# Second input projection: the scales and the first tile are prepared in the stage before it, and the second tile is turned between the first tile's products

**Profile.** The page is one execution under the profiler, slowest core; times in us unless marked ns, Lnnn a source line. Parts: engine busy times, 40 slices in busy tenths (PEclk is TensorE's granted clock), DMA queues, the critical chain, the costliest instruction groups (busy, mean ns, idle before and its releaser), DMA issues.

```text
span 3488.1 us, 55863 instructions
## 1 busy us (share of the span) xinstructions
PE 3282.3 (94%) x21814; PEld 2766.8 (79%) x21814; DVE 1812.6 (52%) x4048; ACT 1335.1 (38%) x2935; POOL 976.7 (28%) x997
## 2 busy tenths in 40 slices
PE   8999999998999979799998999849999999999997
PEld 6877888776777758589855678739999999999997
DVE  3332233315888878532228944376555555565643
ACT  5112411115888822233226832214343334333331
POOL 4237422653221114233202224302211211122121
PEclk9999999998999989899999999859999999999999
DMA  6325323435444276332221133336666766666663
GB/s 185 94 85 182 118 82 100 142 106 168 133 135 123 79 265 237 119 122 74 73 94 43 50 110 115 116 105 194 212 206 208 213 204 214 205 206 217 204 209 95
DMA packets 430693, 509.33 MB, mean 146 GB/s; under 512 B 32860, under 2 KB 355260, under 8 KB 428510
## 3 DMA queue, kind: packets, MB, share of 16 engines
q1 hardware_dynamic: 416318, 452.79, 40.0%
q0 software_dynamic: 12928, 52.43, 5.7%
q10 hardware_dynamic: 1184, 0.53, 0.1%
HBM read 404.39 MB, written 101.28 MB: 145 GB/s over the span
## 4 chain that ended last, share of the span: by engine, by line
PE 85%; DVE 9%; DMA 2%; issue 2%; POOL 1%; SPq 1%; ACT 1%; POOLq 0%; DVEq 0%; ACTq 0%
PE bank L171 22%; PE bank L173 22%; PE bank L172 22%; PE bank L1002 3%; PE bank L974 3%; PE bank L985 3%; PE bank L1986 2%; DVE w_s L2285 2%; PE bank L1010 1%; DVE w_s L2298 1%; PE bank L2417 1%; PE bank L2714 1%; DVE hit L2838 1%; PE bank L444 1%; DVE w_st L2289 1%
## 5 line engine op out<-in xcount | busy, mean ns | idle before, releaser
L171 PE MATMUL bank<-w_hi,hT_hi 128*128 128x512 f32 x768 | 312.7, 407 | 4.9 <-DVE w_lo L594 4.4
L173 PE MATMUL bank<-w_hi,hT_lo 128*128 128x512 f32 x768 | 304.3, 396 | 0.0
L172 PE MATMUL bank<-w_lo,hT_hi 128*128 128x512 f32 x768 | 304.1, 396 | 0.0
L1035 ACT ACTIVATE probs<-scores,rows 128x256 f32<-128x256 f32 (+1 forms) x576 | 258.8, 451 | 70.5 <-DVE rows L1076 67.7
L2759 ACT ACTIVATE e_sil<-bank 128x256 f32<-128x256 f32 x128 | 49.0, 383 | 493.2 <-PE bank L173 493.2
L1076 DVE CUSTOM_DVE_ANT_0 scores<-bank,band 128x256 f32<-128x256 f32 (+1 forms) x576 | 176.9, 363 | 39.6 <-PE bank L974 39.2
L2806 DVE TENSOR_TENSOR e_hid<-e_sil,bank 128x256 f32<-128x256 f32 x128 | 53.4, 417 | 266.4 <-ACT e_sil L2759 266.4
L2977 POOL DMA_INDIRECT out<-e_y,idx x32 | 51.1, 1596 | 472.7 <-DVE e_y L2942 467.8
L171 PEld LDWEIGHTS bank<-w_hi,hT_hi 128*128 128x128 f32 x768 | 145.4, 189 | 43.6 <-issue 12.9
L173 PEld LDWEIGHTS bank<-w_hi,hT_lo 128*128 128x128 f32 x768 | 145.3, 189 | 34.0
L2955 POOL CAST e_hh<-e_hid 128x256 fp32r<-128x256 f32 x128 | 53.5, 418 | 422.3 <-DVE e_hid L2806 422.2
(11 more groups left out here) (360 smaller groups left out, 10305.7 us busy)
## 6 DMA issues: line engine op xcount, KB each, us to landing
e_raw<-in_w_gate SPq DMA_DIRECT2D x64, 1024.0 KB, 5.3
e_raw<-in_w_up SPq DMA_DIRECT2D x64, 1024.0 KB, 5.9
e_raw<-in_w_down SPq DMA_DIRECT2D x64, 1024.0 KB, 5.3
w_raw<-in_w_in SPq DMA_DIRECT2D x48, 512.0 KB, 4.1
w_ada<-in_w_ada SPq DMA_DIRECT2D x48, 512.0 KB
s_o<-rows SPq DMA_DIRECT2D x288, 66.0 KB, 1.9
o_in<-s_o SPq DMA_DIRECT2D x48, 396.0 KB, 4.5
s_qkT<-qkT SPq DMA_DIRECT2D x48, 256.0 KB, 2.3
```

What stands on the lines that cost most here:

```text
L171: pe.matmul(out, left.hi, right.hi, start=start, stop=False)
L172: pe.matmul(out, left.hi, right.lo, start=False, stop=False)
L173: return pe.matmul(out, left.lo, right.hi, start=False, stop=stop)
L1035: end = w.e.activation(pr[:, h, lo:], sc[:, h, lo:], ACT.Exp, bias=row[:, P + h:P + h + 1], scale=-1.0, accum_out=row[:, P + 2 + h:P + 3 + h])
```

**Old kernel.**

| what | value |
|---|---|
| median of 3 runs | 3493.62 us |
| lowest and highest | 3493.58 and 3493.77 us |
| the profiled execution | 3489.97 us |
| its span | 3488.1 us |
| TensorE busy | 3282.3 us (94% of the span) |
| VectorE busy | 1812.6 us (52%) |
| ScalarE busy | 1335.1 us (38%) |
| GpSimd busy | 976.7 us (28%) |

**Reference program.**

```python
# end of first_block
mixed = jnp.concatenate([attn_out, conv_out], axis=-1)
y = jnp.einsum('bse,ed->bsd', mixed, w_out)
x = x + rmsnorm(y, norm_post_g)
...
# start of second_block
h = rmsnorm_2(x, norm_mix_g[l]) * (1.0 + sc1) + sh1
proj = jnp.einsum('bsd,de->bse', h, w_in[l])
u_f, q, k, v = jnp.split(proj, split_cols, axis=-1)
q = rmsnorm_2(q.reshape(B, S, N_KV_HEADS, Q_PER_KV, HEAD_DIM), q_norm_g[l])
k = rmsnorm_2(k.reshape(B, S, N_KV_HEADS, HEAD_DIM), k_norm_g[l])
```

**Modification.** A new scope, FirstTile, holds a buffer for tile 0 of x1 and the scales of the projection. In MixOut the seven small loads are issued after tile 3's store, tile 0 of x1 is read back after tile 5's, its squares are summed and its root is taken after tile 9's, and it is scaled in place after tile 10's. Gain and the queries' scale are worked out there too. In MixIn the loads begin with tile 1. ScalarE splits the first piece of the weights, then tile 0, then the other pieces, with the squares of tile 1 between the third and the fourth. TensorE turns tile 1 after the first of tile 0's two products and not ahead of both.

```diff
+class FirstTile:
+
+
+    def __init__(self, core):
+        self.core = core
+        self.stack, sb = core.scope()
+        self.x, self.sums = sb("first_x1", [P, D]), sb("first_sums", [P, 4])
+        self.gain, self.shift, self.sc = sb("gain1", [P, ND]), sb("shift1", [P, ND]), sb("sc1", [P, ND])
+        self.gq, self.gk = sb("gq", [P, 1]), sb("gk", [P, 1])
+
+    def signals(self, s):
+        self.small_in, self.x_in = s.dma("small2_in", 7), s.dma("first_x1_in", 1)
+        self.gain_out = s.take("gain1_out", 2)
+        self.squared, self.rstd, self.xn_out = s.take("first_squared", 2), s.take("first_rstd", 3), s.take("first_xn_out", 1)
+
+    def act_square(self, w, junk):
+        w.wait_ge(self.x_in, 1)
+        for h in range(2):
+            w.e.activation(junk[h][:, :], self.x[:, h * BANK:(h + 1) * BANK], ACT.Square,
+                           accum_out=self.sums[:, h:h + 1]).then_inc(self.squared.h, 1)
+        w.wait_ge(self.squared, 2)
+
+    def act_scale(self, w):
+        w.wait_ge(self.rstd, 3)
+        w.e.activation(self.x[:, :], self.x[:, :], ACT.Copy, scale=self.sums[:, 3:4]).then_inc(self.xn_out.h, 1)
+
+    def dve_gains(self, w):
+        w.wait_ge(self.small_in, 7)
+        w.e.scalar_tensor_tensor(self.gain[:, :], self.sc[:, :], 1.0, self.gain[:, :], ALU.add, ALU.mult).then_inc(self.gain_out.h, 1)
+        w.e.tensor_scalar(self.gq[:, :], self.gq[:, :], -(HD ** -0.5), None, ALU.mult).then_inc(self.gain_out.h, 1)
+
+    def pool_rstd(self, w):
+        s, done = self.sums, self.rstd
+        w.wait_ge(self.squared, 2)
+        w.e.tensor_tensor(s[:, 2:3], s[:, 0:1], s[:, 1:2], ALU.add).then_inc(done.h, 1)
+        w.wait_ge(done, 1)
+        w.e.tensor_scalar(s[:, 3:4], s[:, 2:3], 1.0 / D, EPS, ALU.mult, ALU.add).then_inc(done.h, 1)
+        w.wait_ge(done, 2)
+        w.e.tensor_tensor(s[:, 3:4], s[:, 3:4], self.core.minus_half[:, 0:1], ALU.pow).then_inc(done.h, 1)
+
+    def sp_small(self, w):
+        io = self.core.io
+        w.e.dma_start(self.gain[:, :], io["norm_mix_g_2"][0].rearrange("(k p) -> p k", p=P),
+                      allow_slow_non_contiguous=True).then_inc(self.small_in.h, 16)
+        for part, tile in ((0, self.shift), (1, self.sc)):
+            w.e.dma_start(tile[:, :], self.core.mod_columns(part), allow_slow_non_contiguous=True).then_inc(self.small_in.h, 16)
+        for h in range(2):
+            for tile, g in ((self.gq, "q_norm_g_2"), (self.gk, "k_norm_g_2")):
+                w.e.dma_start(tile[h * HD:(h + 1) * HD, :], io[g][0].unsqueeze(1),
+                              allow_slow_non_contiguous=True).then_inc(self.small_in.h, 16)
+
+    def sp_x(self, w):
+        w.e.dma_start(self.x[:, :], self.core.s_x1[0:P, :]).then_inc(self.x_in.h, 16)
...
+    SMALL, LOAD, SQUARE = 3, 5, 9
...
+            if t == self.SQUARE:
+                w.wait_ge(self.squared, 2 * t + 2)
+                self.first.act_square(w, self.squares)
+            elif t == self.SQUARE + 1:
+                self.first.act_scale(w)
...
+            if t == self.SQUARE:
+                self.first.dve_gains(w)
...
+            if t == self.SQUARE:
+                self.first.pool_rstd(w)
...
+            if t == self.SMALL:
+                self.first.sp_small(w)
+            elif t == self.LOAD:
+                w.wait_ge(self.x_st[0], 1)
+                self.first.sp_x(w)
...
     def pe(self, w):
         for kind, t in self.walk():
-            if kind == "h":
+            if kind == "h" and t != 1:
                 self.pe_to_h(w, t)
             elif kind == "qkv":
...
     def pe_to_h(self, w, t):
-        xn = self.xns[t % 2]
-        w.wait_ge(self.xn_out, t + 1)
+        xn = self.xns[t % 2] if t else self.first.x
+        w.wait_ge(self.xn_out, t)
...
     def pe_qkv(self, w, t):
         pair, off = self.hT[t // 2 % 2], t % 2 * P
         for j, (lo, n) in enumerate(((FW, FW), (2 * FW, 2 * KVW))):
+            if t == 0 and j == 1:
+                self.pe_to_h(w, 1)
             bank = self.pe_bank(w, "qkv", t, j)
             w.wait_ge(self.hT_lo, 2 * t + 2)
...
     def act(self, w):
-        self.act_norm(w, 0)
-        self.act_norm(w, 1)
+        self.act_weights(w, 0)
+        self.act_to_h(w, 0)
+        self.act_weights(w, 1)
+        self.act_weights(w, 2)
+        self.act_square(w, 1)
+        self.act_weights(w, 3)
+        self.act_scale(w, 1)
         for kind, t in self.walk():
-            if kind == "weights":
-                for i in range(ND // 2):
-                    self.wide.act_split(w, self.w2, IN_W2, i, self.wide_in, self.w_hi)
-                w.wait_ge(self.gain_out, 2)
-            elif kind == "h":
+            if kind == "h" and t:
                 self.act_to_h(w, t)
-                if 1 <= t < NT - 1:
-                    self.act_norm(w, t + 1)
+                if t < NT - 1:
+                    self.act_square(w, t + 1)
+                    self.act_scale(w, t + 1)
             elif kind == "qkv":
                 self.act_qkv(w, t)
             elif kind == "u":
@@ -1590,12 +1665,18 @@
             elif kind == "heads":
                 self.act_heads(w, t)
 
-    def act_norm(self, w, t):
+    def act_weights(self, w, i):
+        self.wide.act_split(w, self.w2, IN_W2, i, self.wide_in, self.w_hi)
+
+    def act_square(self, w, t):
         x, s, xn = self.x1[t % 3], self.sums[t % 4], self.xns[t % 2]
-        w.wait_ge(self.x_in[t % 3], t // 3 + 1)
+        w.wait_ge(self.x_in[t % 3], (t - 1) // 3 + 1)
         w.wait_ge(self.x_turned, 2 * (t - 1))
         w.e.activation(xn[:, :], x[:, :], ACT.Square, accum_out=s[:, 0:1]).then_inc(self.squared.h, 1)
-        w.wait_ge(self.rstd, 2 * t + 2)
+
+    def act_scale(self, w, t):
+        x, s, xn = self.x1[t % 3], self.sums[t % 4], self.xns[t % 2]
+        w.wait_ge(self.rstd, 2 * t)
         w.e.activation(xn[:, :], x[:, :], ACT.Copy, scale=s[:, 1:2]).then_inc(self.xn_out.h, 1)
...
     def dve(self, w):
-        w.wait_ge(self.small_in, 7)
-        w.e.scalar_tensor_tensor(self.gain[:, :], self.sc[:, :], 1.0, self.gain[:, :], ALU.add, ALU.mult).then_inc(self.gain_out.h, 1)
-        w.e.tensor_scalar(self.gq[:, :], self.gq[:, :], -(HD ** -0.5), None, ALU.mult).then_inc(self.gain_out.h, 1)
-        w.wait_ge(self.gain_out, 2)
         for kind, t in self.walk():
             if kind == "weights":
                 for i in range(ND // 2):
...
     def pool(self, w):
-        self.pool_norm(w, 0)
+        self.pool_to_h(w, 0)
         self.pool_norm(w, 1)
         for kind, t in self.walk():
-            if kind == "h":
+            if kind == "h" and t:
                 self.pool_to_h(w, t)
-                if 1 <= t < NT - 1:
+                if t < NT - 1:
...
     def sp(self, w):
-        io = self.core.io
-        for t in range(3):
+        for t in range(1, 5):
             self.sp_x(w, t)
-        w.e.dma_start(self.gain[:, :], io["norm_mix_g_2"][0].rearrange("(k p) -> p k", p=P),
-                      allow_slow_non_contiguous=True).then_inc(self.small_in.h, 16)
-        for part, tile in ((0, self.shift), (1, self.sc)):
-            w.e.dma_start(tile[:, :], self.core.mod_columns(part), allow_slow_non_contiguous=True).then_inc(self.small_in.h, 16)
-        for h in range(2):
-            for tile, g in ((self.gq, "q_norm_g_2"), (self.gk, "k_norm_g_2")):
-                w.e.dma_start(tile[h * HD:(h + 1) * HD, :], io[g][0].unsqueeze(1),
-                              allow_slow_non_contiguous=True).then_inc(self.small_in.h, 16)
-        self.sp_x(w, 3)
-        self.sp_x(w, 4)
         for kind, t in self.walk():
             if kind == "h" and t >= 1:
                 self.sp_x(w, t + 4)
...
-        w.wait_ge(self.xn_out, t - 2)
+        w.wait_ge(self.xn_out, t - 3)
         w.e.dma_start(self.x1[t % 3][:, :], self.core.s_x1[t * P:(t + 1) * P, :]).then_inc(self.x_in[t % 3].h, 16)
```

More of the change, by code:

```diff
@@ L1173, with __init__ @@
 class MixOut:
-    def __init__(self, core, wide, w_out):
-        self.core, self.wide, self.w = core, wide, w_out
+    SMALL, LOAD, SQUARE = 3, 5, 9
+    def __init__(self, core, wide, w_out, first):
+        self.core, self.wide, self.w, self.first = core, wide, w_out, first
         s = core.signals
+        first.signals(s)
         self.stack, sb = core.scope()
@@ L1434, with __init__ @@
 class MixIn:
-    def __init__(self, core, wide, wide_in, tables):
-        self.core, self.wide, self.wide_in, self.tables = core, wide, wide_in, tables
+    def __init__(self, core, wide, wide_in, tables, first):
+        self.core, self.wide, self.wide_in, self.tables, self.first = core, wide, wide_in, tables, first
         s = core.signals
@@ L1443, in __init__ @@
         self.w2 = Split(sb("w_in2_hi", [P, ND, IN_W2], F32R), sb("w_in2_lo", [P, ND, IN_W2], F32R))
-        self.gain, self.shift, self.sc = sb("gain1", [P, ND]), sb("shift1", [P, ND]), sb("sc1", [P, ND])
-        self.gq, self.gk = sb("gq", [P, 1]), sb("gk", [P, 1])
         self.x1 = [sb(f"x1_{i}", [P, D]) for i in range(3)]
```

(18 more changed lines are left out.)

**Outcome.** The edit hardly moved the run time (-0.48%).

The changed kernel takes 3477.12 us (median of 5, 3475.47 to 3478.09) against 3493.62 us, 16.5 us less. The ratio is 0.9952, with an interval from 0.9941 to 0.9962. The two profiled spans are 14.0 us apart (3488.1 and 3474.1 us).

What follows compares the result with a forecast made beforehand. The handover to the second projection, not TensorE, was taken as the bound. From 3493.6 us, 10.6 for tile 1's earlier scaling was subtracted and 0.3 for the small loads added: about 3483.3 us, between 3481.5 and 3486.0.

Steps and rivals of the forecast that it cites:

- the reason given: Boundary to the second projection: reload, norm and small loads of tile 0 leave the path; VectorE scales from 1456.6 us.
- The step that failed: Behind tile 1's scaling: tile 2's norm and turning and tile 1's products follow in old order, later stages only move.
- VectorE's scaling of tile 1: Second projection's start: forecast at about 1473.3 us instead of 1483.92, 10.6 us earlier.
- The start: Boundary after the last store of x1: the store stays, and work still starts at about 1455.4 us.
- The low parts of the weights: Second projection's start: 11.31 us plus about 0.4, ending at about 1471.1 instead of 1483.11 us, 12.0 earlier.
- The price of turning tile 1 between the products: After the low parts: turning waits for the first product, 1.56 us, and its first half takes some 0.6 us.
- 0.3 us had been allowed: MixOut: small loads occupy the queue for about 7 us once; 0.3 us added to the time.
- The rival, a stall behind the small loads: MixOut: loads delay attention rows; some 11 us stall uses up the gain, a little more gives 3496; slower 0.01.

**Why the prediction was too cautious.**

The prediction said 3483.3 us, between 3481.5 and 3486.0; it took 3477.12. That it gets faster was right, and so was the reason given, but 10.3 us were forecast and 16.5 were measured.

**The main cause.** Before, VectorE could not begin on the second projection until tile 0 had been read back and normalised and the last of seven small loads had landed. VectorE's first scaling began 14.1 us after the start of the last store of x1, and in the changed kernel 3.9 us after it. That is the larger gain: the squares of tile 0's heads, the first work on its finished products, start 10.0 us earlier (1480.57 against 1490.60 us). With the small loads alone put back into the second projection all of it was lost: VectorE waited 15.89 us for the last one, and the squares started 38.67 us after the store, where it is 38.53 in the kernel before and 28.47 in the changed one. With the load and the norm of tile 0 put back alone (one run) they started after 36.56 us, and 8.1 us were lost. The two preparations wait side by side, so that either of them holds the start.

**The step that failed.** The forecast put nothing behind the second tile's scaling: "Everything behind it ... follows in the old order, and later stages only move." The order did follow, but the matmuls became faster. Those of 256 columns took 113 ns each where they had taken 118, and tiles 1 to 15 (from the squares of tile 1's heads to those of tile 15's) took 211.42 us instead of 216.15, a gain of 4.7 us that no step of the forecast had; at the end of the stage the lead was 15.2 us. It comes from addresses. The new buffers lie below those of the projection and shift them. The old kernel in its old order, with the projection's buffers put at the changed kernel's addresses, took 211.53 us for the same tiles, and 3490.21 us against 3495.16 in all; the kernel's time alone would not show this for sure (its ratio of 0.9990 has an interval up to 0.9999), the trace does. The changed kernel with 32 unused bytes ahead of its turned tiles took 217.67 us for them, and its whole time was 0.9977 of the old kernel's instead of 0.9952. It isn't the distance of one operand from some boundary either: 32 bytes that brought the old kernel's tiles onto a multiple of 64 left 216.29 us. It took both operands, with the weights on a multiple of 128 bytes and the tiles 64 past one; two gaps of 64 and 96 bytes did that in the old kernel, and it took 211.72 us for these tiles, and 0.9984 of its time in all. Why the two places matter to TensorE was not found.

**Terms of the sum.** VectorE's scaling of tile 1 was forecast 10.6 us earlier and came 10.0 us earlier (1473.92 against 1483.92 us). That these are so close is partly luck, as two terms were off in opposite directions, and a third did more than was counted:

- The start: work was forecast to begin at 1455.4 us, and ScalarE, TensorE and the queue began at 1454.8. The wait for the store was 0.7 us shorter (2.6 us, 3.3 before). With tile 0's load put back it was 3.3 us again, and with the small loads put back it stayed at 2.6. So it goes with tile 0's early load; what makes it so was not tried.
- The low parts of the weights were put at 11.31 us, with 0.4 for handovers and the squares of tile 1. They took 13.1 us, from 1458.59 to 1471.73. The first piece ran beside GpSimd's two low parts of tile 0, and took 3.05 and 1.75 us instead of 2.29 and 0.69, while GpSimd's took 4.54 us instead of 2.54. The forecast saw that the order of these three engines changed, and didn't ask what would now run at the same time. The Trainium skill (SBUF — State Buffer, "SBUF: two separate sides") says that VectorE and GpSimd share a pair of ports, and that an operation of VectorE with two inputs in SBUF shuts GpSimd's reads out while it runs, and the other way round. Both of these have two inputs in SBUF, and the trace agrees: GpSimd's first part, begun 0.36 us ahead of VectorE's, took 1.27 us, about what each takes elsewhere, and its second, begun while VectorE was at work, 3.32. No run of the new order was made without this overlap.
- The price of turning tile 1 between the products, some 1.4 us, was right where it was put: 2.2 us from the last low part to tile 1's scaling, 0.8 before. The end could have had more. With tile 1 turned ahead of both products in the changed kernel, VectorE came to tile 1 1.4 us earlier and tile 2's products stood 2.1 us earlier in the trace; the kernel's time (0.9947 against 0.9952) can't tell the two apart. The changed kernel leaves TensorE idle for 3.57 us ahead of tile 2's turning, and the turning then takes 1.97 us at the lower of the two clock levels, 1.2 GHz (granted clock 0.50), where it takes 1.03 at 2.4 GHz without the gap. The kernel before had such a gap too, of 3.12 us.

Seen from VectorE's first scaling, the new order brings nothing: to the squares of tile 0's heads it takes 24.5 us in both kernels. It saves some 3.1 us between the first scaling and the low parts, 3.02 of which VectorE had waited for the weights' high parts, and pays 1.8 for the collision with GpSimd and 1.4 for the turning.

**What held.** MixOut, the stage before, took the added work for nothing: its last store starts 0.03 us later, although VectorE was busy for 38.09 of 40 us there (1290 to 1330 us); 0.3 us had been allowed. The rival, a stall behind the small loads, did not come about.

**What is not accounted for.** The later stages take 1.2 us back in the two profiled runs (15.2 to 14.0 us), with the lead between 13.2 and 18.4 us on the way. The first of these swings goes with the granted clock (0.61 in the first 15 us of the Fourier stage, and 0.50 in the first 17 us before); the causes of the others were not looked for. The medians of the timed runs are 16.5 us apart, 2.5 more than the profiled runs: the profiled execution of the kernel before took 3489.97 us, 3.65 less than its median, and that of the changed kernel 3476.00, 1.12 less. The 14.0 us lie within the interval of the ratio (13.3 to 20.6 us).

**What to carry to other kernels.**

At a boundary between stages, write down everything that the first operation behind it needs, small loads too. If several of them end within a few us of each other, moving one brings little (here nothing or 2.0 us), and moving all brings the whole distance (here 10.0). When work is moved ahead, ask what it now runs beside. And a change that allocates a buffer moves every buffer above it: compare the spacing of equal matmuls before and after, in a stretch where TensorE never idles, before the difference is put down to the order of the work.

**What the hardware showed unasked.**

Matmuls of 128x128 weights with 256 columns of float32 (those of the Fourier columns, granted clock 1.00, start to start) took 113 ns where the split weights began on a multiple of 128 bytes of SBUF and the turned tiles 64 bytes past one, in six kernels. They took 118 ns with the remainders 64 and 32, and 120 ns with 0 and 96, 0 and 0, or 64 and 64. Those of 512 columns have a mean of 395 ns in the profile in the kernel before and in the changed one, and 390 with 64 and 64. Weights at 64 and tiles at 0 were not tried, so it is open whether the 64 bytes between them decide.

Between the best and the worst of these places lie 6.6 us of this stage (211.42 and 218.02 us), with the same instructions in the same order.
